# Second stage of a one-layer decoder step: where the sample group's value products and their fold stand among the prompt's attention pairs

### What is the reference?

```python
for off in offsets:                      # branches (128,1), (512,4), (2048,16)
    k_g = k_ext[rows]
    v_g = v_ext[rows]
    s = jnp.einsum('qhd,qjhd->hqj', q_blk, k_g) * scale
    m = jnp.max(s, axis=-1, keepdims=True)
    p = jnp.exp(s - m)
    den = jnp.sum(p, axis=-1)
    o = jnp.einsum('hqj,qjhd->qhd', p, v_g) / jnp.transpose(den)[..., None]
...
out = alpha[0] * outs[0] + alpha[1] * outs[1] + alpha[2] * outs[2]
```

### What does the change do?

The value products of the samples are cut into row blocks (`values(g, t)`), and one or two of them stand in each turn of the pair loop, between the scores and the turning of a pair. The sample probabilities of the first group are turned and taken among the last key units, those of the second in the pair loop's second turn. One PSUM bank (`VALUES`, bank 3) is given to the products, so the scores rotate through three banks instead of four, and each head waits for its own bank. ScalarE and VectorE take the turned rows of pair n-2 in turn n, where they took those of n-1. The fold of the samples stands ahead of the last squares, and the wait for the second sample scores ahead of the loop is gone. The buffers of the samples' turned probabilities move to the old keys and the old masks.

```diff
-        spare = pT[:, :, :, :].rearrange("p h t n -> p (h t n)")
         sp0 = tmp("s_probs", [P, SK])
-        sp_of = (sp0[:, :], k_sb[:, :, :].rearrange("p t n -> p (t n)")[:, 0:SK])
-        spT_of = [spare[:, 9 * P * g:9 * P * (g + 1)].rearrange("p (t n) -> p t n", t=9) for g in range(2)]
-        s_out = spare[0:NS, 18 * P + SK:18 * P + SK + W]
+        old_k = k_sb[:, :, :].rearrange("p t n -> p (t n)")
+        sp_of = (sp0[:, :], old_k[:, 0:SK])
+        spT_of = [x.rearrange("p (t n) -> p t n", t=9) for x in (old_k[:, SK:SK + 9 * P], masks[:, A_SN:A_SN + 9 * P])]
+        s_out = sp0[0:NS, 0:W]
+        s_square = old_k[0:NS, 0:W]
         snm = tmp("s_nm", [P, 2, 4])
         sden = tmp("s_den", [P, 2, 2])
-        om = probs[:, 0, :, :]
+        om = qz[:, :, :, :].rearrange("p c b n -> p (c b n)").rearrange("p (g n) -> p g n", g=2)
+        VALUES = 3
...
-                            sp.wait_ge(spv, 2 * g + half + 1)
+                            sp.wait_ge(spv, 3 * g + half + 1)
...
-                pool.wait_ge(pv, WC)
-                for g in range(2):
-                    pool.memset(spT_of[g][:, 8, :], 0.0).then_inc(zeroed, 1)
+                pool.wait_ge(new_ps, 2)
+                pool.wait_ge(turn_ps, 2 * WC)
+                pool.memset(spT_of[0][:, 8, :], 0.0).then_inc(zeroed, 1)
...
+                def take_turned(g):
+                    act.wait_ge(spt_ps, 3 * g + 1)
+                    act.copy(spT_of[g][:, 0:4, :], psum[:, 4, :].rearrange("p (t n) -> p t n", t=4)).then_inc(spt_a, 1)
+
                 for e in range(2 * UNITS):
                     take_keys(e)
                     if e == UNITS + 1:
                         exponent(0)
+                    if e == UNITS + 4:
+                        act.wait_ge(stored, 4 * 16)
+                        take_turned(0)
                 exponent(1)
-                for n in range(N + 2):
+                for n in range(N + 3):
                     if n < N:
                         exponents(n)
-                    if 0 <= n - 1 < N:
-                        take_first_head(n - 1)
-                    if n % NPT == 1 and n > NPT:
+                    if n == 1:
+                        take_turned(1)
+                    if 0 <= n - 2 < N:
+                        take_first_head(n - 2)
+                    if n % NPT == 2 and n > NPT:
                         keep_pair(n // NPT - 1)
-                for g in range(2):
-                    act.wait_ge(spt_ps, g + 1)
-                    act.copy(spT_of[g][:, 0:4, :], psum[:, 3 * g, :].rearrange("p (t n) -> p t n", t=4)).then_inc(spt_a, 1)
...
-                        v.tensor_tensor_reduce(probs[:, n % 3, h, 0:w], psum[:, 2 * (n % 2) + h, 0:w], masks[:, A_PN + a:A_PN + 512],
+                        v.tensor_tensor_reduce(probs[:, n % 3, h, 0:w], psum[:, (2 * n + h) % 3, 0:w], masks[:, A_PN + a:A_PN + 512],
...
+                def take_sparse(g):
+                    v.wait_ge(spt_ps, 3 * g + 2)
+                    v.tensor_copy(spT_of[g][0:SPARSE, 4:8, :], psum[0:SPARSE, 5, :].rearrange("p (t n) -> p t n", t=4)).then_inc(spt_v, 1)
+
+                def take_new(g):
+                    v.wait_ge(spt_ps, 3 * g + 3)
+                    v.tensor_copy(spT_of[g][0:NS, 8, :], psum[0:NS, 4, 0:P]).then_inc(spt_v, 1)
+
+                def take_values(g):
+
+                    v.wait_ge(spv, 3 * (g + 1))
+                    v.scalar_tensor_tensor(om[:, g, :], psum[:, VALUES, :], sden[:, g, 1:2], masks[:, A_BD:A_BD + W],
+                                           ALU.mult, ALU.mult).then_inc(om_ok, 1)
+
                 for e in range(2 * UNITS):
                     take_keys(e)
                     if e == UNITS:
                         v.wait_ge(masks_in, 16)
                         read_scores(0)
-                v.wait_ge(stored, 4 * 16)
+                    if e == UNITS + 4:
+                        v.wait_ge(stored, 4 * 16)
+                        take_sparse(0)
+                        v.wait_ge(zeroed, 2)
+                    if e == UNITS + 5:
+                        take_new(0)
                 read_scores(1)
                 for n in range(N + 4):
+                    if n == 2:
+                        v.wait_ge(sp_ok, 2)
+                        step(v.reciprocal(sden[:, :, 1], sden[:, :, 0]))
+                        settle()
                     if n < N:
                         read_pair(n)
-                    if 0 <= n - 1 < N:
-                        take_second_head(n - 1)
-                    if n % NPT == 0 and 0 < n <= N:
+                    if n == 1:
+                        take_sparse(1)
+                        take_new(1)
+                    if n == 9:
+                        take_values(0)
+                    if n % NPT == 2 and n > NPT:
+                        mix(n // NPT - 1)
+                    if 0 <= n - 2 < N:
+                        take_second_head(n - 2)
+                    if n % NPT == 1 and n > NPT:
                         invert(n // NPT - 1)
-                    if n % NPT == 1 and n > NPT:
-                        mix(n // NPT - 1)
+                    if n == N + 1:
+                        take_values(1)
+                    if n == N + 3:
+                        v.wait_ge(fold, 1)
+                        v.tensor_copy(s_out, psum[0:NS, 0, :]).then_inc(out_ok, 1)
+                        v.wait_ge(out_ok, 1)
+                        v.tensor_tensor_reduce(s_square, s_out, s_out, 1.0, 0.0, ALU.mult, ALU.add, attn_sq[0:NS, NPT:])
                     if n % NPT == 3 and n > NPT:
                         add_squares(n // NPT - 1)
-                v.wait_ge(zeroed, 3)
-
-                def take_turned(g):
-                    sparse, new = (1, 2) if g == 0 else (6, 7)
-                    v.wait_ge(spt_ps, g + 1)
-                    v.tensor_copy(spT_of[g][0:SPARSE, 4:8, :], psum[0:SPARSE, sparse, :].rearrange("p (t n) -> p t n", t=4)).then_inc(spt_v, 1)
-                    v.tensor_copy(spT_of[g][0:NS, 8, :], psum[0:NS, new, 0:P]).then_inc(spt_v, 1)
-
-                take_turned(0)
-                take_turned(1)
-                v.wait_ge(sp_ok, 2)
-                step(v.reciprocal(sden[:, :, 1], sden[:, :, 0]))
-                settle()
-                for g in range(2):
-                    v.wait_ge(spv, 2 * (g + 1))
-                    v.scalar_tensor_tensor(om[:, g, :], psum[:, 4 + g, :], sden[:, g, 1:2], masks[:, A_BD:A_BD + W],
-                                           ALU.mult, ALU.mult).then_inc(om_ok, 1)
-                v.wait_ge(fold, 1)
-                v.tensor_copy(s_out, psum[0:NS, 0, :]).then_inc(out_ok, 1)
-                v.wait_ge(out_ok, 1)
-                v.tensor_tensor_reduce(mixed[0:NS, :], s_out, s_out, 1.0, 0.0, ALU.mult, ALU.add, attn_sq[0:NS, NPT:])
...
-                    if n >= 2:
-                        pe.wait_ge(sc_read, 2 * (n - 1))
                     for h in range(2):
-                        lo = h * HD
-                        pe.matmul(psum[:, 2 * (n % 2) + h, 0:(i + 1) * P], qT[lo:lo + HD, c, i * P:(i + 1) * P],
+                        lo, m = h * HD, 2 * n + h
+                        if m >= 3:
+                            pe.wait_ge(sc_read, m - 2)
+                        pe.matmul(psum[:, m % 3, 0:(i + 1) * P], qT[lo:lo + HD, c, i * P:(i + 1) * P],
...
+                    else:
+                        pe.wait_ge(spt_v, 4)
...
+                def turn_probs(g):
+                    pe.wait_ge(sp_ok, g + 1)
+                    pe.wait_ge(ssc_read, g + 1)
+                    for t in range(4):
+                        last = pe.transpose(psum[:, 4, t * P:(t + 1) * P], sp_of[g][:, t * P:(t + 1) * P], ident)
+                    last.then_inc(spt_ps, 1)
+                    for t in range(4):
+                        last = pe.transpose(psum[0:SPARSE, 5, t * P:(t + 1) * P],
+                                            sp_of[g][:, WIN + t * SPARSE:WIN + (t + 1) * SPARSE], ident)
+                    last.then_inc(spt_ps, 1)
+
+                def turn_new(g):
+                    pe.wait_ge(spt_a, g + 1)
+                    pe.transpose(psum[0:NS, 4, 0:P], sp_of[g][:, WIN + 4 * SPARSE:], ident).then_inc(spt_ps, 1)
+
+                def values(g, t):
+                    if t == 0:
+                        pe.wait_ge(spt_a, g + 1)
+                        if g:
+                            pe.wait_ge(om_ok, g)
+                    if t == 4:
+                        pe.wait_ge(spt_v, 2 * g + 1)
+                    if t == 8:
+                        pe.wait_ge(spt_v, 2 * g + 2)
+                    k = SPARSE if 4 <= t < 8 else P
+                    rows_ = arrived(pe, "v", g, t // 4) if t < 8 else None
+                    for b in range(4):
+                        lo = 32 * b
+                        rhs = rows_[b][0:k, t % 4, :] if t < 8 else v_sb[:, NPT, :]
+                        last = pe.matmul(psum[lo:lo + 32, VALUES, :], spT_of[g][0:k, t, lo:lo + 32], rhs,
```

(61 more changed lines are left out.)

### What did one profiled run look like?

How to read it: one execution, slowest core, us unless ns; L and a number is a source line. 1 busy time by engine, 2 the same in 40 slices (tenths; PEclk the granted TensorE clock), 3 DMA queues, 4 the chain that set the end, 5 groups by cost and what they waited for, 6 DMA issues and landing times.

```text
span 1267.2 us, 18716 instructions
## 1 busy us (share of the span) xinstructions
PE 1133.8 (89%) x5505; PEld 450.5 (36%) x5505; DVE 511.1 (40%) x1178; ACT 185.3 (15%) x385; POOL 326.4 (26%) x320
## 2 busy tenths in 40 slices
PE   3899999998869998789999999999797988989965
PEld 1334444465423444233333333333232322323322
DVE  3103133045512546834444444344333434334457
ACT  2100100145500121011111111011100101011101
POOL 1100000000001001054445444444343443344400
PEclk9899999999888999899999999999998999899978
DMA  9965441199058000389999989897999989998495
GB/s 338 380 262 209 171 132 49 56 314 337 4 141 327 39 34 5 149 327 406 367 379 395 345 353 347 332 369 302 412 363 411 382 356 413 369 370 338 180 392 242
DMA packets 68412, 351.66 MB, mean 278 GB/s; under 512 B 14135, under 2 KB 14195, under 8 KB 34918
## 3 DMA queue, kind: packets, MB, share of 16 engines
q1 hardware_dynamic: 48766, 309.94, 63.9%
q0 software_dynamic: 18320, 37.07, 7.8%
q10 hardware_dynamic: 1240, 3.78, 0.8%
HBM read 336.03 MB, written 34.13 MB: 292 GB/s over the span
## 4 chain that ended last, share of the span: by engine, by line
PE 31%; DMA 13%; issue 5%; SPq 4%; DVE 3%; POOL 0%; ACT 0%; POOLq 0%; DVEq 0%
PE psum L1384 22%; DMA sb_stream<-w_exp_up 12%; PE psum L1410 8%; SPq L730 1%; DMA sb_stream<-expert_rows 1%; PE psum L1390 1%; SPq L1298 1%; SPq L1433 1%; DVE sb_work L2125 1%; DMA sb_work<-h_rows,sb_piece 1%; PE psum L1323 1%; DVE sb_work L2095 0%; DVE sb_x L2103 0%; PE psum L1339 0%; DVE sb_work L2102 0%
## 5 line engine op out<-in xcount | busy, mean ns | idle before, releaser
L1357 POOL DMA_INDIRECT sb_work<-h_rows,sb_piece x220 | 243.7, 1108 | 220.4 <-DVE sb_piece L1347 165.8
L1384 PE MATMUL psum<-sb_stream,sb_h2T 128*64 128x512 f32 x832 | 201.2, 627 | 32.4 <-DMA sb_stream<-w_exp_up 32.3
L1384 PE MATMUL psum<-sb_stream,sb_convg 128*64 128x512 f32 x832 | 189.3, 597 | 5.9 <-DMA sb_stream<-w_exp_up 4.0
L1410 PE MATMUL psum<-sb_stream,sb_hbuf 128*64 128x512 f32 x832 | 187.4, 592 | 0.0
L1520 POOL DMA_INDIRECT expert_rows<-sb_attn,sb_row x52 | 53.4, 1027 | 197.8 <-DVE sb_attn L1845 196.8
L1384 PEld LDWEIGHTS psum<-sb_stream,sb_h2T 128*64 128x64 f32 x832 | 57.2, 143 | 128.2 <-issue 127.7
L1410 PEld LDWEIGHTS psum<-sb_stream,sb_hbuf 128*64 128x64 f32 x832 | 59.6, 137 | 118.4 <-issue 118.3
L643 PE MATMUL psum<-sb_hT,sb_stream 128*128 128x512 f32 x192 | 87.2, 610 | 3.5 <-DMA sb_stream<-w_in 3.5
L1384 PEld LDWEIGHTS psum<-sb_stream,sb_convg 128*64 128x64 f32 x832 | 55.2, 137 | 97.5 <-issue 94.1
L707 PE MATMUL psum<-sb_stream,sb_hT 128*128 128x512 f32 x192 | 86.2, 606 | 0.0
L1585 ACT ACTIVATE sb_hbuf<-psum 128x256 f32<-128x256 f32 x53 | 20.4, 384 | 422.5 <-PE psum L1384 421.1
(11 more groups left out here) (332 smaller groups left out, 1097.2 us busy)
## 6 DMA issues: line engine op xcount, KB each, us to landing
sb_stream<-w_exp_gate SPq DMA_DIRECT2D x65, 1024.0 KB, 7.3
sb_stream<-w_exp_up SPq DMA_DIRECT2D x65, 1024.0 KB, 9.8
sb_stream<-w_exp_down SPq DMA_DIRECT2D x65, 1024.0 KB, 14.3
sb_stream<-w_ada SPq DMA_DIRECT2D x12, 2048.0 KB, 17.5
sb_stream<-expert_rows SPq DMA_DIRECT2D x7, 2048.0 KB, 20.2
sb_stream<-w_in SPq DMA_DIRECT2D x6, 2048.0 KB, 15.4
sb_stream<-cache_k SPq DMA_DIRECT2D x8, 1024.0 KB, 11.8
sb_stream<-cache_v SPq DMA_DIRECT2D x8, 1024.0 KB, 15.2
```

The costliest lines, as they stand in the source:

```text
L1357: pool.indirect_dma_start(xg[:, u, g * PD:(g + 1) * PD], None, h_pieces, bass.IndirectOffsetOnAxis(ap=piece[:, u, g:g + 1], axis=0), bound ...
L1384: last = pe.matmul(psum[lo:lo + LANE, 0, :].rearrange("p (a n) -> p a n", a=2), xT[c % 2][:, k, lo:lo + LANE], gu[j][:, k, :, :], start=(k ...
L1410: last = pe.matmul(psum[lo:lo + LANE, 4 + n, :], hidT[:, k, lo:lo + LANE], dn[j][:, k, n * 512:(n + 1) * 512], start=(k == 0), stop=(k == 1))
```

### What were the times without the change?

| | before |
|---|---|
| median time of 3 runs | 1267.62 us (1267.19 to 1273.59) |
| profiled execution: time, span | 1269.02 us, 1267.2 us |
| TensorE busy (PE) | 1133.8 us, 89% |
| VectorE busy (DVE) | 511.1 us, 40% |
| ScalarE busy (ACT) | 185.3 us, 15% |
| mean granted TensorE clock | 0.952 |
| first matmul of stage 3 | at 390.80 us |

### What was predicted before the run?

TensorE was taken to set the order of stage 2 without being full: 61 us work + 6 idle + 4 lowered clock = 71 instead of 93.1 us, about 22 less, so 1267.6 - 22 = 1246 us, between 1241 and 1254 us.

### Faster or slower?

New time over old: 0.976, so faster.

| | before | changed |
|---|---|---|
| median time | 1267.4 us (1266.05 to 1273.59, 4 runs) | 1237.99 us (1232.81 to 1239.94, 4 runs) |
| ratio | | 0.976 (95% interval 0.9724 to 0.9796) |
| span of the profiled execution | 1267.2 us | 1236.5 us |
| TensorE busy | 1133.8 us | 1115.0 us |
| mean granted TensorE clock | 0.952 | 0.970 |

The kernel became 29.4 us faster. Of the 1267.2 - 1236.5 = 30.7 us between the profiled spans, stage 2 accounts for 141.08 - 112.04 = 29.04 us.

The account below looks back on a forecast made before the run.

Parts of the forecast that it names:

- TensorE sets the order of stage 2, but it isn't full there: Stage 2: pairs run 297.7 to 354.4 us, sample products alone behind; six stretches hold 71.1 us TensorE work in 93.1 us.
- The work, put at 61 us at full clock: TensorE's 71.1 us of work in stage 2's six stretches, weighted with each stretch's granted clock, is about 61 us.
- The loss to a lowered clock: Stage 2's changed stretch: 4 us added to the full-clock work for TensorE's lowered clock.
- the remaining idle time: Stage 2: 6 us of TensorE idle left, at the loop's start and the last mixing.
- the sum of 71 us: Stage 2's changed stretch: 61 + 6 + 4 = 71 us instead of 93.1 us, about 22 us less.
- the late load: Last load of cached values, stage 2: its buffer comes free in the fourth pair, so the 5.20 us wait goes.
- The scores' three banks suffice, as VectorE has time to spare: Pair loop of stage 2: three banks are enough for the scores because VectorE has spare time; no size given.
- The strongest way to the other side: Stage 2: chunks hold up the pairs' chain, clock stays low; ends 29 us later, near 1297 us; slower by over 0.5%: 0.02.

### Why was the prediction right in direction and 8 us short?

The main cause of the gain: the sample value products and their fold stand among the prompt's pairs instead of alone behind them. TensorE fills its waits with work of its own, hardly a gap is left, and its granted clock in this stretch is at the upper level. Over the stretch from the last key scores to stage 3, TensorE's idle time went from 22.05 to 3.82 us, and its busy time from 72.00 to 60.25 us for nearly the same work as the clock went from 0.85 to 1.00. With the products and the fold put behind the pairs again and the rest as changed, the kernel took 1266.74 us, as long as before (ratio 1.0011, 0.9974 to 1.0049). The stretch then took 95.55 instead of 64.07 us, with 21.63 us idle and a clock of 0.80. The fold put behind alone cost 4.06 us of this stretch. That the clock rose because the gaps were filled is in part argued: with the products behind the pairs, it was 0.62 and 0.64 at the loop's two ends, but 1.00 in its middle, where TensorE was busy for only 24.62 of 29.01 us. And with three score banks alone, the kernel before had a clock of 0.69 with no more idle time than unchanged (21.34 us).

- "TensorE sets the order of stage 2, but it isn't full there": right. VectorE and ScalarE kept their 34.8 and 32.0 us of work and found room for it in 64.07 us.
- The work, put at 61 us at full clock: nearly right. Counted from the end of the last key scores, as the prediction did, the changed stretch takes 63.16 us and holds 59.34 us of TensorE work at a clock of 1.00; 1.5 us of work had moved ahead.
- The loss to a lowered clock, put at 4 us, and the remaining idle time, put at 6 us: these terms failed, and with them the sum of 71 us. They measured nothing and 3.82 us. The sum is 7.84 us too long, of which the clock makes 4 us, the idle time 2.18 us, and the work the rest. The prediction carried over a part of the lowered clock from the kernel before, where it had been 0.69 to 0.92 in all pieces of the stretch but the first. In the changed kernel all five pieces show 1.00.
- Outside the sum stood what the clock does behind the stage: the first 16 products of stage 3 took 8.80 us before and 7.10 us in the changed kernel. With only the fold put back behind the last squares they took 8.80 us again, and the kernel 1241.84 us in its one run.
- That the late load goes: right. The wait of 5.20 us for the last cached values is gone. With the products behind the loop it was back at 6.21 us. With only the second group's products and the fold there the load stayed early, and 12.79 us were lost all the same, to gaps and clock.
- "The scores' three banks suffice, as VectorE has time to spare": right for the kernel as changed, but the reason is wrong. What matters is the order in which VectorE does its work, not its spare time. With three banks alone, the kernel before took 1295.39 us in one run, beside 1274.98 us unchanged, though VectorE was busy for only 7.22 us of four turns' 21.11 us. With the products among the pairs but the turned rows taken one pair behind, it took 1264.43 us: TensorE waited for VectorE's read of the scores, and that read stood behind the take of rows which TensorE had just turned. Four turns then took 20.70 us. Of the 5.72 us more than in the changed kernel, 2.62 us were waits, and 3.10 us came because the score products of a pair's two heads, side by side in 1.13 us in the changed kernel, ran one after the other. With four banks, in a kernel that leaves the samples' attention incomplete, the four turns took 15.96 us, and two pairs behind with three banks 14.98 us.

So the parts don't add up one by one. The products bring the gain, they need a bank, the missing bank would cost most of it, and taking the rows two pairs behind pays for the bank. The prediction didn't see this, and had the right sign because the change had all three.

The strongest way to the other side was that the chunks hold up the chain of the pairs, at a clock at the lower level. It didn't come about in the changed kernel. With the rows one pair behind, the chain was held up and 21.41 us of the stretch were lost. But it was held up by the score bank and not by the chunks: with three banks and no chunks among the pairs, the kernel before lost 27.74 us of its stretch. The clock was 0.69 there, and 0.96 with the chunks.

The Trainium skill, on the page "Perfetto Trace Analysis", section "Optimization Strategy", says that stages whose most-contended engine differs may gain by being interleaved, and that a gap that repeats on the engine that should be full can mean too little PSUM for the next tile. Here TensorE was the busiest engine in both stages, and interleaving them paid all the same: 64.07 against 95.55 us. The trace agrees on the second point: a wait of up to 1.13 us for a score bank, ten times in the run with three banks and one pair behind, and none with four banks.

### What carries over to other kernels?

When the fullest engine has a stage with many small waits and, behind it, a block of independent work of its own, cut the block to about the size of the waits and put it between: it fills the waits, and on TensorE the clock may add to it (here 11.75 us less busy time, beside 18.23 us less idle time). Count the PSUM banks that the block takes, and where a rotation loses one, follow the ring of who frees the bank; another engine's hand-over may have to fall one step further behind. Look for the loss in busy time too and not only in waits: products that ran side by side can fall apart. Test such parts together and one by one, because each alone may be worth nothing or a loss.

### What was not expected of the hardware?

The same instructions differed in time by what stood around them. The four score matmuls of a pair's two heads took 1.13 us together in the changed kernel. With a wait between the heads, in the kernel with three banks and rows one pair behind, each head's two took 1.12 us, at a clock of 1.00 in both.

The clock didn't follow the length of the turns. In the kernel before with three banks, four turns had a mean clock of 0.60, between the two levels of 1.2 and 2.4 GHz and near the lower, with 1.37 us idle. With the same banks, rows one pair behind and the value blocks in the turns, the clock stayed at 1.00 with 2.62 us idle, although the turns were as long (20.70 against 21.11 us). With the fold put behind the last squares, a wait of 2.23 us stood ahead of these and the fold took 3.50 us; with the fold ahead of them, the wait was 0.39 us and the fold took 1.90 us.
